# Mixture-of-experts decoder layer: tail operations only for jobs of 128 columns and more

## What was changed

`LOW` is the number of classes down to and with 128 columns, and `low`, read from the table, the job at which the classes below 128 columns begin. On SyncE, ScalarE, VectorE and GpSimd the job loop becomes two, one from 0 to `low` as before and one from `low` to `final` without the tail: no `b_tail` load, no gather and scatter of quarter rows, no tail bias and gate. TensorE, which had its loops by class already, leaves out the tail's dispatch matmuls and its two transposes in jobs below 128 columns, and VectorE makes the one-hot matrix for 128 slots there and works on 128 columns instead of 160. Semaphores that a tail step raised are raised by its neighbour instead; the bias rows have a semaphore for the tail of their own.

```diff
@@ -53,6 +53,7 @@
 EARLY = 4
+LOW = WIDTHS.index(P) + 1
 LISTS = MORE + LOOPS
@@ -246,7 +247,7 @@
         s_down = sem("s_down")
-        s_b_row, s_biased = sem("s_b_row"), sem("s_biased")
+        s_b_row, s_b_tail, s_biased = sem("s_b_row"), sem("s_b_tail"), sem("s_biased")
         s_in = sem("s_in")
@@ -340,11 +341,11 @@
-            def load_b_row(row):
+            def load_b_row(row, tail=True):
                 sp.dma_start(b_row[:, :], row.to_broadcast((P, D))).then_inc(s_b_row, 16)
-                for q in range(QUARTERS):
+                for q in range(QUARTERS if tail else 0):
                     sp.dma_start(b_tail[q * TAIL:(q + 1) * TAIL, :],
-                                 row[:, q * QW:(q + 1) * QW].to_broadcast((TAIL, QW))).then_inc(s_b_row, 16)
+                                 row[:, q * QW:(q + 1) * QW].to_broadcast((TAIL, QW))).then_inc(s_b_tail, 16)
@@ -395,8 +396,9 @@
             load_b_row(b_dn[0:1, :])
-            with sp.Fori(0, final) as before:
-                j = before + 1
+            low = sp.value_load(table[0:1, 0, T_ENDS + LOW - 1:T_ENDS + LOW], min_val=LOW, max_val=JOBS)
+
+            def load_job(j, tail):
                 e = sp.value_load(table[0:1, 0, bass.ds(j, 1)], min_val=0, max_val=EXPERTS - 1)
@@ -411,11 +413,15 @@
                 apart(sp)
-                load_b_row(b_dn[bass.ds(e, 1), :])
-
-            for s in s_sum:
-                sp.wait_ge(s, added(final))
-                apart(sp)
+                load_b_row(b_dn[bass.ds(e, 1), :], tail)
+
+            with sp.Fori(0, low) as before:
+                load_job(before + 1, True)
+            with sp.Fori(low, final) as before:
+                load_job(before + 1, False)
+
+            sp.wait_ge(s_sum[0], added(final))
+            apart(sp)
             for i in range(NT):
@@ -530,28 +536,30 @@
-            def dispatch(job):
+            def dispatch(job, tail=True):
...
                 wait(pe, s_val, job)
-                for part, m in ((0, P), (1, QP)):
+                for part, m in ((0, P), (1, QP)) if tail else ((0, P),):
                     for i in range(NT):
...
-            def turn_x(job):
-
-                for s in s_gat:
-                    pe.wait_ge(s, job * 16 + 16)
-                for h in range(2):
-                    last = pe.transpose(tail_bank[:, h * QP:(h + 1) * QP], x_rows[0:QP, 1, h * P:(h + 1) * P], ident)
-                last.then_inc(s_xtr, 1)
+            def turn_x(job, tail=True):
+
+                pe.wait_ge(s_gat[0], job * 16 + 16)
+                if tail:
+                    pe.wait_ge(s_gat[1], job * 16 + 16)
+                    for h in range(2):
+                        last = pe.transpose(tail_bank[:, h * QP:(h + 1) * QP], x_rows[0:QP, 1, h * P:(h + 1) * P],
+                                            ident)
+                    last.then_inc(s_xtr, 1)
                 for piece in range(2):
...
                         last = pe.transpose(ub[piece + 2][:, c * P:(c + 1) * P], x_rows[:, 0, k * P:(k + 1) * P], ident)
-                    last.then_inc(s_xtr, 1)
+                    last.then_inc(s_xtr, 1 if tail or piece == 1 else 2)
@@ -621,12 +629,12 @@
                     if u == 2:
-                        dispatch(j + 1)
+                        dispatch(j + 1, width >= P)
                 for n in range(DN):
...
                         pe.wait_ge(s_out_of, out_of(j, GU - 1))
-                        turn_x(j + 1)
+                        turn_x(j + 1, width >= P)
                 if width > P:
@@ -694,19 +702,21 @@
-            def copy_x(job):
-                for piece in range(3):
+            def copy_x(job, tail=True):
+                for piece in range(0 if tail else 1, 3):
                     ac.wait_ge(s_xtr, job * 3 + piece + 1)
-                    ac.activation(x_piece(piece), turned(piece), ACT.Copy).then_inc(s_xcol, 1)
-
-            def y_out(j, half):
+                    ac.activation(x_piece(piece), turned(piece), ACT.Copy)\
+                      .then_inc(s_xcol, 1 if tail or piece == 2 else 2)
+
+            def y_out(j, half, tail=True):
...
                 cols = y_rows[:, 0, half * 512:half * 512 + 512]
-                ac.activation(cols, cols, ACT.Copy, scale=gate_cur[:, 0:1]).then_inc(s_yrow, 1)
-                if half == 1:
+                ac.activation(cols, cols, ACT.Copy, scale=gate_cur[:, 0:1])\
+                  .then_inc(s_yrow, 2 if half == 1 and not tail else 1)
+                if half == 1 and tail:
                     ac.wait_ge(s_biased, biased(j, 2))
@@ -742,12 +752,12 @@
-            def units(j, width):
+            def units(j, width, tail):
...
                     if u == 0:
-                        y_out(j - 1, 1)
+                        y_out(j - 1, 1, tail)
                     gate_sigmoid(j, u, width)
@@ -755,12 +765,19 @@
-            with ac.Fori(0, final) as j:
-                units(j, SLOTS)
+            low = ac.value_load(table[0:1, 0, T_ENDS + LOW - 1:T_ENDS + LOW], min_val=LOW, max_val=JOBS)
+
+            def run_job(j, width, tail):
+                units(j, width, tail)
                 split_down(j, DN - 1)
-                copy_x(j + 1)
+                copy_x(j + 1, tail)
                 gate_up_bias(j + 1)
                 y_out(j, 0)
+
+            with ac.Fori(0, low) as j:
+                run_job(j, SLOTS, True)
+            with ac.Fori(low, final) as j:
+                run_job(j, P, False)
@@ -770,7 +787,7 @@
-            units(final, FINAL)
+            units(final, FINAL, False)
             root(1, slice(0, EARLY))
@@ -911,15 +928,16 @@
-            def hot(job):
+            def hot(job, tail=True):
...
                     ve.wait_ge(s_disp, job)
-                shape = (P, NT, P + QP)
-                ve.tensor_tensor(onehot[:, :, :],
+                slots = P + QP if tail else P
+                shape = (P, NT, slots)
+                ve.tensor_tensor(onehot[:, :, 0:slots],
                                  rank_col[:, :].rearrange("p (i o) -> p i o", o=1).to_broadcast(shape),
-                                 kc[:, K_IOTA:K_IOTA + P + QP].rearrange("p (o s) -> p o s", o=1).to_broadcast(shape),
+                                 kc[:, K_IOTA:K_IOTA + slots].rearrange("p (o s) -> p o s", o=1).to_broadcast(shape),
                                  ALU.is_equal).then_inc(s_hot, 1)
@@ -979,19 +997,20 @@
-            def add_bias(j, part):
+            def add_bias(j, part, tail):
                 ve.wait_ge(s_down, down_n(j, 2 + part))
                 if part == 0:
-                    ve.wait_ge(s_b_row, (j + 1) * 16 * (QUARTERS + 1))
-                    for s in s_sum:
-                        ve.wait_ge(s, added(j))
+                    ve.wait_ge(s_b_row, (j + 1) * 16)
+                    ve.wait_ge(s_sum[0], added(j))
                 if part < 2:
...
                 else:
+                    ve.wait_ge(s_b_tail, (j + 1) * 16 * QUARTERS)
+                    ve.wait_ge(s_sum[1], added(j))
                     ve.wait_ge(s_xcol, j * 3 + 4)
                     last = ve.tensor_tensor(y_rows[0:QP, 1, 0:QW], tail_bank[0:QP, 0:QW], b_tail[0:QP, :], ALU.add)
-                last.then_inc(s_biased, 1)
+                last.then_inc(s_biased, 2 if part == 1 and not tail else 1)
@@ -1016,22 +1035,29 @@
-            with ve.Fori(0, final) as j:
+            low = ve.value_load(table[0:1, 0, T_ENDS + LOW - 1:T_ENDS + LOW], min_val=LOW, max_val=JOBS)
+
+            def run_job(j, width, tail):
                 for u in range(GU):
...
                         slot_values(j + 1)
-                    out_of_psum(j, u, SLOTS)
+                    out_of_psum(j, u, width)
                     if u > 0:
...
                     if u == 0:
-                        hot(j + 1)
-                    times_sigmoid(j, u, SLOTS)
+                        hot(j + 1, tail)
+                    times_sigmoid(j, u, width)
                     if u % 2 == 0 and u > 0:
...
                 down_rest(j, DN - 1)
-                for part in range(3):
-                    add_bias(j, part)
+                for part in range(3 if tail else 2):
+                    add_bias(j, part, tail)
+
+            with ve.Fori(0, low) as j:
+                run_job(j, SLOTS, True)
+            with ve.Fori(low, final) as j:
+                run_job(j, P, False)
@@ -1090,7 +1116,7 @@
             ve.wait_ge(s_end_gather, 16)
-            ve.wait_ge(s_b_row, (final + 1) * 16 * (QUARTERS + 1))
+            ve.wait_ge(s_b_row, (final + 1) * 16)
             ve.scalar_tensor_tensor(end_rows, b_row[:, :], gate_next[:, 0:1], end_rows, ALU.mult, ALU.add)\
@@ -1147,7 +1173,7 @@
-            def rows(job):
+            def rows(job, tail=True):
@@ -1160,7 +1186,7 @@
                 if not isinstance(job, int):
-                    for s in s_sum:
+                    for s in s_sum if tail else s_sum[0:1]:
                         po.wait_ge(s, added(job - 1))
@@ -1181,18 +1207,18 @@
                 apart(po)
```

(31 more changed lines are left out.)

## The computation

```python
# x: (1, 1024, 1024) float32, 32 experts, top 4 of them per token
h = pool_mixer(x, pool_w, pool_scale)
x = layer_norm(ALPHA * x + h, mix_ln_g, mix_ln_b)

logits = x2d @ router_w + router_b
top_vals, top_idx = lax.top_k(logits, 4)
gates = softmax(top_vals)
# for each expert e, on the rows routed to it:
def expert_ffn(xb, w_gu, b_gu, w_dn, b_dn):      # w_gu: (1024, 2048), w_dn: (1024, 1024), float32
    h = xb @ w_gu + b_gu
    g = minimum(h[..., 0::2], 7.0)
    up = clip(h[..., 1::2], -7.0, 7.0)
    glu = g * sigmoid(1.702 * g)
    return ((up + 1.0) * glu) @ w_dn + b_dn
# out[token] = sum over its 4 experts of gate * expert_ffn(row)
x = layer_norm(ALPHA * x + out, ffn_ln_g, ffn_ln_b)
```

## Where the time went without the edit

| what | value |
|---|---|
| median time | 1587.16 us |
| profiled execution, its own time | 1585.18 us |
| span of the profile | 1583.4 us |
| mean granted TensorE clock | 0.973 |
| PE busy | 1489.3 us (94%) |
| PE weight load busy | 1362.1 us (86%) |
| DVE busy | 898.0 us (57%) |
| ACT busy | 585.9 us (37%) |
| POOL busy | 397.0 us (25%) |
| DMA | 496.22 MB in 243586 packets, mean 313 GB/s |

### Its profile

The page is one execution under the profiler, slowest core; times in us unless marked ns, Lnnn a source line. Parts: engine busy times, 40 slices in busy tenths (PEclk is TensorE's granted clock), DMA queues, the critical chain, the costliest instruction groups (busy, mean ns, idle before and its releaser), DMA issues.

```text
span 1583.4 us, 45788 instructions
## 1 busy us (share of the span) xinstructions
PE 1489.3 (94%) x18000; PEld 1362.1 (86%) x18000; DVE 898.0 (57%) x1768; ACT 585.9 (37%) x1031; POOL 397.0 (25%) x543
## 2 busy tenths in 40 slices
PE   7839999999999999999999999999999999999970
PEld 6729999999999999888899998889999998888860
DVE  4755444555555555544555545555566666666578
ACT  3522333333333433333343333334444444444332
POOL 1331101222112122211222222122223222222236
PEclk9959999999999999999999999999999999999985
DMA  8877777998888998888899989889999999999962
GB/s 285 289 287 224 265 260 272 334 323 290 287 298 316 326 337 296 305 305 305 316 347 333 310 310 310 311 322 359 359 364 368 369 369 369 369 368 368 367 225 117
DMA packets 243586, 496.22 MB, mean 313 GB/s; under 512 B 17477, under 2 KB 26933, under 8 KB 243408
## 3 DMA queue, kind: packets, MB, share of 16 engines
q1 hardware_dynamic: 227696, 451.89, 79.4%
q0 software_dynamic: 15840, 43.57, 10.8%
HBM read 460.10 MB, written 35.39 MB: 313 GB/s over the span
## 4 chain that ended last, share of the span: by engine, by line
PE 79%; DVE 7%; DMA 7%; issue 3%; ACT 2%; SPq 1%; POOL 0%; POOLq 0%; ACTq 0%; DVEq 0%
PE pair L567 50%; PE pair L586 7%; DMA raw<-w_dn 6%; PE pair L588 6%; PE pair L587 6%; PE pair L598 5%; DVE w_parts L979 2%; PE pair L553 2%; PE pair L466 1%; ACT w_parts L743 1%; PE pair L441 1%; PE pair L539 1%; DVE end_stats L1045 1%; DMA x_t<-x 1%; SPq L341 0%
## 5 line engine op out<-in xcount | busy, mean ns | idle before, releaser
L567 PE MATMUL pair<-x_cols,raw 128*64 128x132 f32 (+7 forms) x13824 | 938.3, 274 | 3.5 <-issue 3.5
L567 PEld LDWEIGHTS pair<-x_cols,raw 128*64 128x64 f32 (+1 forms) x13824 | 923.7, 149 | 17.0 <-issue 16.2
L979 DVE TENSOR_TENSOR w_parts<-raw,w_parts 128x2048 fp32r<-128x2048 f32 x124 | 283.6, 2287 | 71.1 <-ACT w_parts L743 71.1
L1196 POOL DMA_INDIRECT sum_rows<-y_rows,idx_cur x64 | 119.9, 1873 | 737.2 <-issue 717.5
L732 ACT ACTIVATE sig<-inner 128x160 f32<-128x160 f32 (+1 forms) x256 | 85.3, 333 | 586.1 <-DVE inner L1006 585.6
L743 ACT ACTIVATE w_parts<-raw 128x2048 fp32r<-128x2048 f32 x128 | 244.0, 1906 | 104.6 <-DMA raw<-w_dn 82.7
L1006 DVE TENSOR_SCALAR inner<-pair,bias_cur 128x160 f32<-128x160 f32 (+1 forms) x256 | 97.3, 380 | 290.4 <-PE pair L567 289.0
L586 PE MATMUL pair<-w_parts,act_parts 128*128 128x512 f32 x512 | 208.2, 407 | 13.7 <-DVE act_parts L973 9.4
L588 PE MATMUL pair<-w_parts,act_parts 128*128 128x512 f32 x512 | 201.6, 394 | 0.0
L587 PE MATMUL pair<-w_parts,act_parts 128*128 128x512 f32 x512 | 201.6, 394 | 0.0
L586 PEld LDWEIGHTS pair<-w_parts,act_parts 128*128 128x128 f32 x512 | 97.2, 190 | 39.5 <-issue 14.5
(11 more groups left out here) (150 smaller groups left out, 904.7 us busy)
## 6 DMA issues: line engine op xcount, KB each, us to landing
raw<-w_gu SPq DMA_DIRECT2D x256, 1024.0 KB, 13.1
raw<-w_dn SPq DMA_DIRECT2D x128, 1024.0 KB, 15.1
b_row<-b_dn SPq DMA_DIRECT2D x32, 512.0 KB
x_t<-x SPq DMA_DIRECT2D x8, 512.0 KB, 8.1
x_rows<-x_t SPq DMA_DIRECT2D x8, 512.0 KB, 6.6
sum_rows<-y_rows SPq DMA_DIRECT2D x8, 512.0 KB, 4.3
b_tail<-b_dn SPq DMA_DIRECT2D x128, 32.0 KB
fin<-sum_rows SPq DMA_DIRECT2D x8, 512.0 KB, 12.8
```

The lines of the kernel that those rows point to most:

```text
L567: last = pe.matmul(ub[r][c:c + group, t * SLOTS:t * SLOTS + width], w[:, k, t, c:c + group], x_cols[:, k, 0:width], start=t == 0 and k == ...
L979: ve.tensor_tensor(w_parts[:, 1, n % PARTS], raw[:, GU // 2 + h, k0:k0 + 4], w_parts[:, 0, n % PARTS].bitcast(F32), ALU.subtract).then_inc ...
L1196: po.indirect_dma_start(out=to[:, :], out_offset=bass.IndirectOffsetOnAxis(ap=idx_cur[0:m, part:part + 1], axis=0), in_=y_rows[0:m, part, ...
```

## Forecast, written ahead of the run

DMA was taken to bound the 112-column jobs, DMA and TensorE the 120-column ones. Five jobs at 1.3 us (6.5 us) plus four at 0.7 us (2.8 us) gave about 9 us less: 1578 us, range 1571 to 1583.5.

## Measured

The kernel needs nearly the same time, 0.49% less.

The changed kernel takes 1579.15 us (median of 5 runs, 1578.56 to 1580.55), the kernel before 1587.16 us in the same comparison. The ratio is 0.9951 with a 95% interval of 0.9940 to 0.9962: 8.0 us faster. The profiled execution took 1579.15 us, its span is 1577.3 us.

A forecast was written before the change was run, and what follows sets the result against it.

The forecast's parts named there:

- Two limits close together: Jobs below 128 columns: DMA saturated in both classes; TensorE has no slack at 120 columns and 1.3 us at 112.
- The price by bytes: Tail transfers in jobs below 128 columns: about 0.39 MB of 14.5 MB a job, 1.1 us a job at 368 GB/s.
- a guess that small packets cost more: Tail's indirect transfers: by time rather than bytes maybe 1.5 us a job or more; as much as 15 us in all.
- half of the indirect queue's packets: Indirect queue, 5.1 us a job: half of its packets taken as tail, so by time 1.5 us or more may go.
- Four 120-column jobs at 0.7 us: The four 120-column jobs, bound by both DMA and TensorE, gain 0.7 us each, 2.8 us.
- The feared cost of a second loop: Entering a second loop on four engines: instruction fetch on saturated DMA stalls some microseconds, 1590 us; slower by over 0.2%: chance 0.03.

## Review

### Why the prediction was right in time and direction, and what was off in its sum

The cause of the gain is DMA traffic, as forecast. With only the tail's transfers put back in the nine jobs below 128 columns (b_tail loads, gather and scatter of quarter rows), and with TensorE's, VectorE's and ScalarE's savings kept, the kernel took 1588.06 us, ratio 1.0002 to the kernel before with an interval of 0.9993 to 1.0012, and a 112-column job lasted 39.45 us again instead of 37.55. With VectorE's and ScalarE's work put back alone the 112-column job stayed at 37.5 to 37.8 us, with TensorE's alone too. Below, the period is the length of a job, and "us of 16 engines" is the time of packets divided by the 16 DMA engines that share them.

**Two limits close together.** The prediction said that 112-column jobs are bound by DMA and 120-column jobs by both DMA and TensorE. At 112 columns that held: 0.45 us of TensorE work put back alone cost 0 to 0.3 us a job. At 120 columns DMA alone had set the period before the change, TensorE close behind it: with only the transfers back the four jobs took 159.9 us, against 160.0 before and 155.3 after, although TensorE kept its savings. After the change TensorE seems to be next in line there, since with its work back alone it was busy throughout, the DMA share fell to 1.02 and the last two of the four jobs had 39.2 us against 38.5 and 38.7; but that profile was of an execution of 1583.26 us, 2.5 us over the median of its kernel (1580.76), and the same two jobs had 37.9 to 39.2 us in kernels that left TensorE as changed and put back less than the whole traffic, so the size of TensorE's share is not settled. The sign to read the DMA limit from was in the profile before: both classes had the same period, 39.4 and 39.5 us, although the matmuls of one are 7% narrower, and the DMA share was the same in both.

**The price by bytes was too low.** The prediction put 1.3 us on each 112-column job, from 0.39 MB of 14.5 MB (1.1 us by bytes) and a guess that small packets cost more. Measured are 1.9 to 2.0 us in four of the five and 0.4 us in the first, 8.2 us in all instead of 6.5. Bytes don't order the transfers: each is 128 KB a job, and put back they cost 0.7 us of period (scatter), 0.3 us more (gather) and 0.8 us (b_tail loads):

| put back | its own packets, us of 16 engines a job | all packets, us of 16 engines a job | 112-column period, us |
|---|---|---|---|
| nothing | | 39.5 | 37.52 to 37.61 |
| scatter | 0.8 | +0.8 | 38.2 to 38.4 |
| gather and scatter | 1.2 | +1.2 | 38.6 |
| b_tail loads | 0.4 | +0.9 | 38.4 |
| all three | 1.5 | +2.1 | 39.45 |

The column of all packets can't price a transfer by itself: the DMA share is 1.05 to 1.06 in all five kernels, so it grows with the period whatever lengthens it. The own packets' time can, and it fits scatter and gather but not the b_tail loads. The prediction also took half of the indirect queue's packets for tail; by the trace they are 192 of 480 a job, and what left this queue is 1.2 us of 16 engines a job (5.1 before, 4.0 after).

The scatter's price was to be seen in advance: by the packet records of the whole trace before, its packets of 1 KB with addition take 101 ns each, against 91 ns for a 2 KB packet of the weights and 50 ns for a 1 KB packet of a plain load. It is the addition and not the small size alone: in the 112-column jobs the main scatter's 4 KB packets with addition take 327 ns, the gathers' 4 KB packets 168 ns. The gather of tail rows was not made of small packets at all, but of 32 packets of 4 KB a job. The Trainium skill, "DMA: Bandwidth & Descriptors", section Specifications, gives 512 B as the smallest transfer for line rate; for plain loads this trace agrees, as far as its 1 KB and 2 KB packets go (50 and 91 ns, 20.5 and 22.5 GB/s an engine), while the 1 KB packets of the adding scatter run at half of that, 10.1 GB/s. The same section has about 358 GB/s as a core's HBM limit, as half of what two cores share; here one core ran alone, and these jobs moved 368 GB/s before and 376 GB/s after.

**Four 120-column jobs at 0.7 us.** Measured are 4.7 us over the four, 1.2 us each, in the profiled pair, of which 0.7 and 0.9 us in the last two. The transfers alone bring 4.6 us of it back; TensorE's removed work, 0.45 us a job by its length, is not a part to be added to that. Together the nine jobs gained 12 to 13 us, not the 9.3 us of the sum.

**What came out again at the end was not foreseen.** GpSimd's drain, a sequencer instruction with which the program ends, went from 4.4 to 8.2 us; the prediction put nothing on the end. Without it the change would be worth about 12 us; with it 8.0 us were measured, and the forecast of 9 us came close to that by luck: two errors of 3 to 4 us stood against each other. The run that shows it: with the last jobs untouched but 23 small indirect gathers added in the wide jobs the drain was 4.65 us and the kernel took 1574.78 us, 4.4 us less than the changed kernel and 12.4 us less than the kernel before.

**The feared cost of a second loop** did not show. With nothing changed but the loops divided in two on SyncE, ScalarE, VectorE and GpSimd the kernel took 1587.38 us, ratio 0.9999 (0.9989 to 1.0008).

**How the DMA gain reaches the end** can be followed in one 112-column job. Before, the last part of the down projection and the transposes ahead of it waited for VectorE, which was late because ScalarE had split down weights that had landed late:

```profile
1409.98 0.41 PE L548 MATMUL pair<-kc,x_rows 128*128 128x128 f32 x2 [0.40 <-DVE inner L1007]
...
1415.10 0.50 PE L586 MATMUL pair<-w_parts,act_parts 128*128 128x512 f32 x1 [0.75 <-DVE w_parts L979]
```

and after:

```profile
1410.72 0.50 PE L594 MATMUL pair<-w_parts,act_parts 128*128 128x512 f32 x1 [0.19 <-DVE w_parts L997]
```

The names in the brackets are VectorE's, but giving VectorE and ScalarE their old work back cost the 112-column jobs 0.2 us at most, and the chain of waits behind them leads back to the load of `w_dn`. In the chain that ended last it takes 17.1 to 17.9 us of each 112-column job before, and 11.1 to 11.3 us in the last three looped ones after (start, us); one of each, before:

```profile
1420.12 17.58 DMA raw<-w_dn
```

and after:

```profile
1414.52 11.27 DMA raw<-w_dn
```

**What stays open:** how much TensorE's own work is worth at 120 columns. Then why the b_tail loads cost 0.8 us of period a job when their own packets last 0.4 us of 16 engines. SyncE's four issues are not it, since four loads of 4 bytes a partition in their place cost about 0.1 us of period. The rest lies in other packets of the queue, which got slower; what slows them was not tried. And what in the indirect transfers sets the drain. In the eleven kernels measured it goes with their number in the whole program: 8.2 us in the five kernels with 111, 4.8 us in the one with 121, 4.4 us in the four with 130, 4.65 us in the one with 134, of which 23 were small. That is no simple rule.

### What to carry to other kernels

Where two job sizes have the same period though TensorE's work differs, look for something else that sets it; here the DMA share was the same in both, and it was DMA, and the waits that named a compute engine were its echo. Put one thing back at a time to find out: two causes close together don't add up. Price a removed transfer by the time its own packets take on 16 engines, in the trace, and take that as a lower bound (1.5 us here, against 1.1 by bytes and 1.9 to 2.0 measured). And compare the very end of the two traces, drains included: a third of what the jobs gained was lost in GpSimd's drain, its last instruction but for semaphores, and the shares of busy time don't show it.

### What the runs showed of the hardware

- The drain of GpSimd at the end of the program takes 4.4 to 4.8 or 8.2 us, by how many indirect transfers the whole run had issued: 8.19 us in the changed kernel (111), 4.65 us with 23 further gathers of 16 KB each, the last of them over 400 us before the drain, and 4.44 us in the kernel before (130).
- A 1 KB packet of the adding indirect scatter takes 101 ns, a plain 1 KB packet 50 ns, a 2 KB packet of the weights 91 ns. At 4 KB it is 327 ns with addition and 168 ns in the gathers.
- An indirect gather of 128 quarter rows of 1 KB went as 32 packets of 4 KB a job, the adding scatter of 128 such rows as 128 packets of 1 KB.
- Four loads of 32 KB, each one row of 1 KB to 32 partitions, took 0.4 us of 16 engines by their own packets; with them the queue's share rose by 0.9 us and the period by 0.8 us.
